# Casting cache gathers, turned last logits, a fourth x buffer, and nine blocks of x1 kept in SBUF

### What is the reference?

```python
mod = (silu(c) @ w_ada + b_ada)                 # sh1, sc1, g1, sh2, sc2, g2
h = rmsnorm(x) * (1 + sc1) + sh1
q, k, v, u, vs = split(h @ w_in)                # 4 heads, two softmax maps each
past_k, past_v = cache_k[page_table], cache_v[page_table]   # samples only
o = (softmax(q1 k1) - lam * softmax(q2 k2)) @ v
o = rmsnorm(o, g_subln) * (1 - lam_init)
sg = u * spatial_gate(layernorm(vs))
x1 = x + g1 * (concat(o, sg) @ w_o)
h2 = rmsnorm(x1) * (1 + sc2) + sh2
y = top-1 of 4 groups, top-2 of 4 experts inside, SwiGLU experts of width 512
x2 = x1 + g2 * y                                # out: rmsnorm(x2, g_final)
```

### Which lines change?

- The cache gathers write bfloat16 directly: the transfer casts. The three float32 buffers and the VectorE casts are gone; the gathers rotate through eight bfloat16 buffers, seven are issued ahead, and TensorE waits for the transfer itself.
- The x tiles of the first stage rotate through four buffers instead of three, and the rows of b_ada through two instead of one, issued earlier.
- x1 of nine of the 17 blocks stays in SBUF, in space that is free by then, to the final stage. The other eight (0, 1, 2, 4, 7, 10, 12, 14) go to DRAM through two buffers and come back through three.
- The logits of blocks 12 to 15 take the router weights as the stationary operand and 128 rows of h2 as the moving one, and the 20 x 128 result is transposed, as the blocks before them did four at a time.
- Router scratch moves to other space; of the first row gathers of the expert stage three instead of two go ahead of the weight gathers 1 to 3.

```diff
-        x4.append(A1[:, 16384:32768].bitcast(F32).rearrange("p (a c) -> p a c", a=4)[:, :, 1792:2048])
+        x4 += [A1[:, 16384:32768].bitcast(F32).rearrange("p (a c) -> p a c", a=4)[:, :, c:c + 256] for c in (1792, 1536)]
...
-        bac = A1[:, 26624:27648].bitcast(F32)
+        bac = [A1[:, c:c + 1024].bitcast(F32) for c in (22528, 26624)]
...
-        xbuf = [i % 3 for i in range(32)] + [0]
+        xbuf = [i % 4 for i in range(31)] + [0, 1]
...
-        gt_b = [W3[:, 4096 + i * 2048:4096 + (i + 1) * 2048].rearrange("p (r d) -> p r d", r=4) for i in range(2)]
+        gt_b = [A2[:, 8192 + i * 2048:8192 + (i + 1) * 2048].rearrange("p (r d) -> p r d", r=4) for i in range(6)]
+        gt_b += [W3[:, 4096 + i * 2048:4096 + (i + 1) * 2048].rearrange("p (r d) -> p r d", r=4) for i in range(2)]
...
-        gt_f = [A2[:, 8192 + i * 4096:8192 + (i + 1) * 4096].bitcast(F32) for i in range(3)]
...
-        x1b = [W3[:, i * 2048:(i + 1) * 2048].bitcast(F32) for i in range(2)]
-        x1b += [A2[:, 4096 + i * 2048:4096 + (i + 1) * 2048].bitcast(F32) for i in range(2)]
...
+        apart = [0, 1, 2, 4, 7, 10, 12, 14]
+        rest = [t for t in range(17) if t not in apart]
+        homes = [xt[0][:], xt[1][:], XN[:, 0:2048].bitcast(F32), XN[:, 2048:4096].bitcast(F32),
+                 EB[:].rearrange("p a h c -> p (a h c)")[:, 0:2048].bitcast(F32), A1[:, 49408:51456].bitcast(F32),
+                 A2[:, 14336:16384].bitcast(F32), A2[:, 4096:6144].bitcast(F32), A2[:, 6144:8192].bitcast(F32)]
+        x1o = [W3[:, i * 2048:(i + 1) * 2048].bitcast(F32) for i in range(2)]
...
         seq = [0, 1, 16] + list(range(2, 16))
+        going = [t for t in seq if t in apart]
+
+        def x1_of(t):
+            return homes[rest.index(t)] if t in rest else x1o[going.index(t) % 2]
...
-        x1r = [A2[:, i * 2048:(i + 1) * 2048].bitcast(F32) for i in range(4)]
+        x1r = [A2[:, 0:2048].bitcast(F32), A2[:, 2048:4096].bitcast(F32), A2[:, 18432:20480].bitcast(F32)]
+
+        def x1_at(blk):
+            return homes[rest.index(blk)] if blk in rest else x1r[apart.index(blk) % 3]
...
-                        gb = gt_b[kgroup(s, k) % 2]
+                        gb = gt_b[kgroup(s, k) % 8]
                         if k % 2 == 0:
-                            pe.wait_ge(*v_cast.at(kgroup(s, k)))
+                            pe.wait_ge(*d_gt[kgroup(s, k) % 8].at(kgroup(s, k)))
...
-                        pe.wait_ge(*v_cast.at(vgroup(s, k)))
+                        pe.wait_ge(*d_gt[vgroup(s, k) % 8].at(vgroup(s, k)))
...
+                    elif t < 16:
+                        mm = pe.matmul(bank[0:20, 0:128], wrt[:, dk, :], h2T4[:, dk, o:o + 128], start=(dk == 0), stop=(dk == 7))
...
+                if t < 12:
+                    for j in range(4):
+                        mm = pe.transpose(bank[:, j * 20:(j + 1) * 20], lgT[0:20, j * 128:(j + 1) * 128], idf[0:20, 0:20])
+                else:
+                    mm = pe.transpose(bank[:, 0:20], lgT1[0:20, (t - 12) * 128:(t - 11) * 128], idf[0:20, 0:20])
...
-            def cast(n):
-                if n < 128:
-                    dve.wait_ge(*d_gt[n % 3].at(n))
-                    if n >= 2:
-                        o = n - 2
-                        s, G = o // 32, o % 32
-                        dve.wait_ge(*p_s.at(('kt', s, G * 2 + 1) if G < 16 else ('pv', s, (G - 16) * 4 + 2)))
-                    dve.tensor_copy(gt_b[n % 2], gt_f[n % 3].rearrange("p (r d) -> p r d", r=4)).then_inc(*v_cast.inc(n))
...
                         dve.tensor_copy(KTp[0], bKv.rearrange("p (x t) -> p x t", x=8)).then_inc(*v_s.inc(('ktc', s, k)))
-                        cast(kgroup(s, k) + 1)
...
-                    if k % 4 == 0:
-                        cast(vgroup(s, k) + 1)
...
+                if t in apart and going.index(t) >= 2:
+                    n = going.index(t)
+                    dve.wait_ge(*d_x1s[n % 2].at(n - 2))
+                dve.tensor_tensor(x1_of(t)[R, :], tmpf[R, :], xbf[p % 4][R, :], ALU.add).then_inc(*v_o.inc(('x1', p)))
...
+                elif t < 16:
+                    dve.tensor_copy(lgT1[0:20, (t - 12) * 128:(t - 11) * 128], banks.ap(('lg', t))[0:20, 0:128]).then_inc(*banks.out(('lg', t)))
...
-                dve.wait_ge(*d_x1r[blk % 4].at(blk))
-                dve.tensor_tensor(t_, t_, x1r[blk % 4][R, :], ALU.add).then_inc(*v_f.inc(('x2', blk)))
+                if blk in apart:
+                    dve.wait_ge(*d_x1r[apart.index(blk) % 3].at(blk))
+                dve.tensor_tensor(t_, t_, x1_at(blk)[R, :], ALU.add).then_inc(*v_f.inc(('x2', blk)))
...
                     table, col = groups[n]
-                    if n >= 3:
-                        pool.wait_ge(*v_cast.at(n - 3))
-                    pool.indirect_dma_start(out=gt_f[n % 3], out_offset=None, in_=table,
-                                            in_offset=bass.IndirectOffsetOnAxis(ap=idx[:, col:col + 1], axis=0)).then_inc(*d_gt[n % 3].inc(n))
+                    if n >= 8:
+                        s, G = (n - 8) // 32, (n - 8) % 32
+                        pool.wait_ge(*p_s.at(('kt', s, G * 2 + 1) if G < 16 else ('pv', s, (G - 16) * 4 + 2)))
+                    pool.indirect_dma_start(out=gt_b[n % 8].rearrange("p r d -> p (r d)"), out_offset=None, in_=table,
+                                            in_offset=bass.IndirectOffsetOnAxis(ap=idx[:, col:col + 1], axis=0)).then_inc(*d_gt[n % 8].inc(n))
 
             pool.wait_ge(*v_s.at('idx'))
             pool.wait_ge(*banks.ready('lns'))
-            for n in range(3):
+            for n in range(7):
...
-                    if s == 0 and k == 0:
-                        pages(3)
                     if k < 32 and k % 2 == 0:
-                        pages(kgroup(s, k) + 4)
+                        pages(kgroup(s, k) + 7)
                 elif kind == 'pv' and k % 4 == 0:
-                    pages(vgroup(s, k) + 4)
+                    pages(vgroup(s, k) + 7)
...
-            load_x(0)
-            load_x(1)
+            for i in range(3):
+                load_x(i)
             for i in range(1, 4):
                 load_w(i)
-            load_x(2)
             load_x(3)
...
-                if i == 2:
+                if i in (2, 3):
                     sp.wait_ge(*banks.gone(('ada', 2)))
-                if i >= 3:
-                    sp.wait_ge(*v_st.at(('xn', i - 3 if i < 32 else 30)))
+                if i >= 4:
+                    sp.wait_ge(*v_st.at(('xn', i - 4 if i < 31 else i - 3)))
...
             def b_ada_row(n):
-                if n:
-                    sp.wait_ge(*banks.gone(('ada', n - 1)))
-                sp.dma_start(out=bac[0:5, :], in_=b_ada[:, n * 512:(n + 1) * 512].to_broadcast([5, 512])).then_inc(*d_bac.inc(n))
+                if n > 11:
+                    return
+                sp.wait_ge(*banks.gone(('ada', n - 2 if n > 5 else 3)))
+                sp.dma_start(out=bac[n % 2][0:5, :], in_=b_ada[:, n * 512:(n + 1) * 512].to_broadcast([5, 512])).then_inc(*d_bac[n % 2].inc(n))
...
-            for i in range(2, 7):
+            for i in range(2, 8):
                 x_load(i)
+            b_ada_row(4)
+            b_ada_row(5)
...
-                    x_load(g * 4 + 7 + j)
-                if g < 4:
-                    b_ada_row(4 + 2 * g)
-                x_load(g * 4 + 9)
-                x_load(g * 4 + 10)
+                    x_load(g * 4 + 8 + j if g < 6 else g * 4 + 7 + j)
                 if g < 4:
                     mod_keep(4 + 2 * g)
-                    b_ada_row(5 + 2 * g)
+                    b_ada_row(6 + 2 * g)
+                if g < 6:
+                    x_load(g * 4 + 10)
+                if g < 5:
+                    x_load(g * 4 + 11)
+                if g < 4:
                     mod_keep(5 + 2 * g)
+                    b_ada_row(7 + 2 * g)
 
 
             sp.wait_ge(*v_st.at(('xn', 31)))
@@ -2043,22 +2057,24 @@
                     rows = 128 if t < 16 else 32
                     if i + 4 < 17:
                         x_again(i + 4)
-                    sp.wait_ge(*v_o.at(('x1', i)))
-                    sp.dma_start(out=x1scr[t * 128:t * 128 + rows, :], in_=x1b[i % 4][0:rows, :]).then_inc(*d_x1s[i % 4].inc(i))
-
-
-            def x1_load(blk):
-                rows = 128 if blk < 16 else 32
-                if blk >= 4:
-                    sp.wait_ge(*v_f.at(('x2', blk - 4)))
-                sp.dma_start(out=x1r[blk % 4][0:rows, :], in_=x1scr[blk * 128:blk * 128 + rows, :]).then_inc(*d_x1r[blk % 4].inc(blk))
+                    if t in apart:
+                        n = going.index(t)
+                        sp.wait_ge(*v_o.at(('x1', i)))
+                        sp.dma_start(out=x1scr[t * 128:t * 128 + rows, :], in_=x1o[n % 2][0:rows, :]).then_inc(*d_x1s[n % 2].inc(n))
+
+
+            def x1_load(n):
+                blk = apart[n]
+                if n >= 3:
+                    sp.wait_ge(*v_f.at(('x2', apart[n - 3])))
```

(57 more changed lines are left out.)

13 lines of the change are left out of this document (3 added, 10 removed).

### Where does the old version spend its time?

How to read it: one execution, slowest core, us unless ns; L and a number is a source line. 1 busy time by engine, 2 the same in 40 slices (tenths; PEclk the granted TensorE clock), 3 DMA queues, 4 the chain that set the end, 5 groups by cost and what they waited for, 6 DMA issues and landing times.

```text
span 1959.8 us, 30803 instructions; the slowest of 8 cores (1896.7 to 1959.8 us)
## 1 busy us (share of the span) xinstructions
PE 1270.4 (65%) x10476; PEld 744.4 (38%) x10476; DVE 915.6 (47%) x1852; ACT 725.5 (37%) x1026; POOL 344.7 (18%) x374
## 2 busy tenths in 40 slices
PE   2278775687478787786757766874327898887200
PEld 0144443454364464364435432332313444443100
DVE  0245543454455565566456676663502232222377
ACT  1233322341376475475536632431001222221233
POOL 1000000000122222322222230000011222221231
PEclk9588877898698798787868877896568999898655
DMA  9946755564597998988999773498397676777694
GB/s 158 191 104 133 149 119 80 144 135 92 174 269 229 250 263 231 266 225 221 261 241 261 206 204 107 145 154 177 77 337 210 242 220 202 223 269 247 206 319 166
DMA packets 88923, 387.37 MB, mean 198 GB/s; under 512 B 15827, under 2 KB 33952, under 8 KB 67905
## 3 DMA queue, kind: packets, MB, share of 16 engines
q0 software_dynamic: 51744, 290.76, 59.7%
q1 hardware_dynamic: 37030, 94.65, 14.4%
HBM read 494.89 MB, written 105.42 MB: 306 GB/s over the span
## 4 chain that ended last, share of the span: by engine, by line
PE 31%; DMA 30%; DVE 16%; issue 10%; ACT 7%; another core or an unknown queue 1%; SPq 1%; POOL 1%; DVEq 1%; ACTq 0%; POOLq 0%
DMA s_A<-wbscr,s_A 8%; DMA s_A<-cache_v,s_xn 5%; DMA s_A<-cache_k,s_xn 5%; PE pb L516 4%; PE pb L664 3%; PE pb L858 3%; PE pb L885 3%; PE pb L865 3%; PE pb L523 2%; DMA s_A<-w_ada 2%; DMA s_xt<-xp 2%; DMA s_A<-b_ada 2%; PE pb L683 2%; DMA s_W<-h2scr,s_A 2%; DMA x1scr<-s_W 2%
## 5 line engine op out<-in xcount | busy, mean ns | idle before, releaser
L1014 ACT ACTIVATE s_W<-pb,s_cst 128x1024 bf16<-128x1024 f32 (+1 forms) x288 | 304.6, 1066 | 191.8 <-PE pb L647 190.9
L664 PE MATMUL pb<-s_A,s_W 128*128 128x129 bf16 x2176 | 204.8, 243 | 85.9 <-DVE s_W L1386 44.9
L1429 DVE CAST s_W<-s_A 128x2048 bf16<-128x2048 f32 x128 | 156.8, 1225 | 128.4 <-DMA s_A<-cache_v,s_xn 69.2
L664 PEld LDWEIGHTS pb<-s_A,s_W 128*128 128x128 bf16 x2176 | 144.8, 107 | 161.0 <-issue 159.7
L1738 DVE TENSOR_TENSOR s_W<-s_W,pb 128x512 bf16<-128x512 f32 x48 | 33.0, 687 | 274.8 <-PE pb L865 274.8
L858 PE MATMUL pb<-s_A,s_W 128*128 128x512 bf16 x384 | 108.1, 432 | 57.6 <-DMA s_A<-wbscr,s_A 56.7
L516 PE MATMUL pb<-s_A,s_W 128*128 128x512 bf16 (+2 forms) x568 | 137.5, 400 | 2.9 <-ACT s_W L937 2.9
L647 PE MATMUL pb<-s_A 64*128 64x256 bf16 (+1 forms) x1152 | 124.2, 298 | 1.2 <-issue 1.2
L683 PE MATMUL pb<-s_idb,s_W 128*128 128x128 bf16 x1024 | 91.6, 240 | 48.2 <-DVE s_W L1429 24.4
L720 PE MATMUL pb<-s_W,s_A 128*64 128x512 bf16 x256 | 96.1, 446 | 25.3 <-DVE s_W L1429 17.5
L1836 POOL DMA_INDIRECT s_A<-cache_k,s_xn x64 | 62.2, 972 | 272.3 <-DVE s_W L1429 217.1
(11 more groups left out here) (305 smaller groups left out, 2146.0 us busy)
## 6 DMA issues: line engine op xcount, KB each, us to landing
wbscr<-w_exp POOLq DMA_DIRECT2D x64, 768.0 KB, 12.0
yscr<-s_W SPq DMA_DIRECT2D x48, 512.0 KB, 3.6
s_A<-xp SPq DMA_DIRECT2D x26, 512.0 KB, 7.0
s_A<-w_ada POOLq DMA_DIRECT2D x12, 1024.0 KB, 17.7
s_xt<-xp SPq DMA_DIRECT2D x22, 512.0 KB, 8.6
s_A<-x1scr SPq DMA_DIRECT2D x16, 512.0 KB, 7.2
yp<-s_A SPq DMA_DIRECT2D x16, 512.0 KB, 6.2
s_A<-w_in POOLq DMA_DIRECT2D x8, 640.0 KB, 65.1
```

The source lines that it names most:

```text
L664: mm = pe.matmul(acc[:, m * 129:(m + 1) * 129], PT[j % 4][:, m * 2 + pos, qb * 128:(qb + 1) * 128], VS[:, _pblk(u, pos), h, 0:129], start= ...
L1014: act.activation(PT[j % 4][:, :, col0:256], ps[:, :, col0:256], AF.Exp, bias=negC, scale=0.125).then_inc(*a_p.inc(j))
L1429: dve.tensor_copy(gt_b[n % 2], gt_f[n % 3].rearrange("p (r d) -> p r d", r=4)).then_inc(*v_cast.inc(n))
```

### How long did it take before?

| | |
|---|---|
| time, median of 3 runs | 1963.97 us (1961.96 to 1975.04) |
| the profiled execution | 1961.35 us, span of the slowest core 1959.8 us |
| spans of the 8 cores | 1896.7 to 1959.8 us |
| granted TensorE clock, mean by core | 0.800 to 0.812 |
| TensorE busy | 1270.4 us, 65% of the span |
| VectorE, ScalarE, GpSimd busy | 915.6, 725.5, 344.7 us |
| casts of gathered rows on VectorE | 128, 156.8 us |
| chain that ended last, by engine | TensorE 31%, DMA 30%, VectorE 16%, issue 10%, ScalarE 7% |

### Did it help?

Change in run time: -5.0%.

| | before | after |
|---|---|---|
| median | 1969.51 us (1961.96 to 1984.01, 4 runs) | 1871.95 us (1869.42 to 1874.86, 4 runs) |
| profiled execution, span of the slowest core | 1959.8 us | 1872.9 us |
| VectorE busy | 915.6 us | 773.3 us |
| TensorE busy | 1270.4 us | 1246.1 us |

The ratio is 0.9497, 95% interval 0.9433 to 0.956: 5% faster. The forecast was 1,885 us. A fourth run of the kernel before moved its median from 1963.97 to 1969.51 us.

A forecast was written before the change was run, and what follows sets the result against it. Taken as bound in stages, by transfers as much as engines: 1,964 - 35 - 30 - 20 - 4 = 1,875 us, said as 1,885 for losses at the stage borders; 8 times in 10 between 1,825 and 1,940.

The forecast's parts named there:

- First stage: Start of the kernel: a fourth x buffer and second bias buffer give back at most about 88 us; counted 35 us.
- Attention: Sample attention: VectorE casts go and up to seven gathers are out instead of three, smoothing bursts; counted 30 us.
- The forecast's bound: Sample attention: float32 rows must still be read, DMA at 0.90, so it can't shrink much more than 10%, 65 us.
- Output stage: Output stage, waits of 33.4 and 24.6 us: nine of 17 stores go, the rest keep their distance; counted 20 us.
- Last logits: The change to the last logits was claimed to be worth about 1 us.
- Final stage: Final stage: VectorE is busy in dependent steps and didn't wait for the dropped x1 loads; 0 to 5 us.
- The other side: Sample attention: casting gathers slower by 1.19, stage about 120 us longer, kernel about 2,030 us; slower by over 1%: 0.07.
- losses at the stage borders: Between stages: some of the summed gain is lost, so 1,885 us was said instead of 1,875.

### Why the time fell, and what the prediction had of it

The kernel became 5% faster, 1969.5 to 1872.0 us. The main cause is that VectorE no longer stands between the cache gathers and what follows them. Before, VectorE waited for each gather and cast it to bfloat16, and GpSimd issued a gather only after the cast of the one three before it. With only the gather part undone the kernel took 1909.5 us, 37.5 us more, and its attention stage (first gather to first output matmul) 688.0 instead of 650.0 us. The kind of transfer is not the cause: with casting transfers kept, but VectorE's work, its waits and the issue rule put back, the stage took 694.4 us. The gain came by two paths, whose shares no run tells apart: TensorE waited for VectorE 161 us in this stage before and 71 us after, and the DMA engines, which had gaps at a busy share of 0.90, were full at 1.02.

Two smaller causes are the fourth x buffer with the second b_ada buffer (undone alone: 1893.5 us, first stage 502.6 instead of 478.7 us) and x1 kept in SBUF (undone alone: 1889.3 us). The three add up to 76.5 us; the medians differ by 97.6 us. The kernel before had a median of 1960.6 us beside those runs, which leaves 12 us, within the intervals.

- The forecast was 1,885 us within 1,825 to 1,940; the time was inside it, by terms of which three were mis-sized.
- **First stage: the forecast counted 35 us, from fewer waits on the x tiles and bias rows; measured 23.** The waits on b_ada went, as said. The mis-sized part is what stands right behind: on the slowest core stores of v and k took 75 us of the chain after, and the x waits fell by 8 us only.
- **Attention: the forecast counted 30 us, from casts removed and bursts smoothed by a deeper queue; measured 42.** The term was too small. The forecast's bound held: with the DMA engines busy 0.90 of the time, the stage could lose about 10%, 65 us. But it counted less than half of that. The share was 1.02 after, and the stage was 6% shorter, so most of the gaps in 0.90 were to be had. They came from VectorE's part: with its waits and issue rule alone put back the share was 0.96, with the casts' work too 0.93. With gathers issued four ahead instead of seven the stage was 8 us longer (total 1882.9 us), so the depth beyond four is the smaller share. VectorE's old waits and issue rule put back cost 20 us of stage, the casts' work alone 3 us, both together 44. The forecast read 27 us of casts in the chain and did not ask what else waited for the cast: on the slowest core GpSimd waited 430 us for casts before it issued a gather, and TensorE 79 us for VectorE's bias factors and row results, 19 us after.
- **Output stage: the forecast counted 20 us, from nine stores of x1 left out; measured 13.8 us in the mean core, 28 in the slowest, 17 in the time with this part undone.** The mechanism was right: four cores had waited 23 to 28 us for stores of x1 behind other traffic. It isn't gone for good. With only the casts' work put back on VectorE, and x1 still kept in SBUF, two cores took 158 us there. What VectorE waited for on core 3, at the addition that makes x1:

```profile
  DMA s_A<-xp: 22.0, 2
```

It was the load of x that came late this time.
- **Last logits, about 1 us:** not told apart; no run undoes them alone. **Final stage, 0 to 5 us: 1.0 us.** The reason given, VectorE's dependent steps, was not tested.
- **The other side: gathers that cast were feared to be slower by 1.19, as an expert copy lands later than a gather, which would have given about 2,030 us.** The direction was right and the size wrong. The median packet of a gather took 0.324 us with the cast and 0.309 without, 5% more; at nearly the same waits and work the stage was 6 us longer, which the ratios of the totals (0.9750 and 0.9734 of the kernel before) don't confirm. The ratio of 1.19 compared a copy within DRAM with a gather, which are different transfers.

The forecast's terms summed to 89 us. The slowest core's stages gave 20.8 (first), 36.7 (attention), 28.2 (output), -4.1 (router), 4.3 (experts) and 1.0 us (final), 86.9 us. That this is near the sum is partly luck, as an overrated first stage and two underrated ones offset each other. The 10 us that were set aside for losses at the stage borders were not needed.

### What carries over to other kernels?

An operation that waits for a transfer, placed in the program of an engine that also serves the bottleneck, costs more than its own time: everything behind it waits too, and so does the next transfer if it is issued only after that operation. Look in the waits for what the bottleneck engine and the issuing engine get from that engine, not only for the operation itself. A DMA share of 0.90 in a stage that hangs on its transfers is room to be had, here 6% of the stage. Moving a cast into a transfer that was already going to read the wide type cost the DMA engines 5% per packet here, and halving the bytes written didn't make it cheaper. Added buffers pay only until a later transfer becomes the wait, as in the first stage, where 51 us of waits went from one core's chain and 21 us of time.

### What was not expected of the hardware?

- Packets of gathers of 8 KB rows took 0.309 us in the median when they wrote 8 KB, and 0.324 us when they cast and wrote 4 KB: their time did not go by the bytes written.
- With seven gathers out instead of three, a gather landed after 29.1 instead of 9.9 us and a stage still got shorter; the expert copies on the same engines went from 11.8 to 28.6 us without being changed.
- The cores do not share the fate of one late transfer: of eight cores with the same program, four waited 23 to 28 us in the output stage before the change and four did not, and the four were the slowest overall.
- Issuing one store on SyncE took 26.0 us in a stretch where expert copies held 78.8% of the DMA engines' time; the issues before it took 0.3 to 1.7 us.
